# Turning a layer's output rows: DMA transposes of two f16 halves in place of TensorE transposes

## The diff under test

The finished f32 row tile is split into two f16 row tiles, the high half by ScalarE and the low half by VectorE, and two DMA transposes on SyncE's queue write them into `H_hi` and `H_lo`. The two halves have two buffers each. TensorE's transposes, their identity matrix and their PSUM areas are gone. The last tile is split and turned in halves of 512 channels: four transposes, issued behind the last store, and the layer's end waits for them. The size of the scratch for DMA descriptors is set to 1024.

```diff
+        h16 = [m.sb("h_rows_hi", [P, 2, D], F16), m.sb("h_rows_lo", [P, 2, D], F16)]
...
                 def load_row(s):
                     if s >= 4:
                         sp.wait_ge(s_st[s % 4], 16 * (s // 4))
-                        sp.wait_ge(s_tr, 2 * (s - 4) + 2)
+                        sp.wait_ge(s_tl, s - 3)
...
+                def turn_row(s):
+                    n, at = n_of(s), first_of(s)
+                    for H, x, done in ((H_hi, h16[0], s_th), (H_lo, h16[1], s_tl)):
+                        sp.wait_ge(done, s + 1)
+                        sp.dma_start_transpose(H[:, :, at:at + n], x[0:n, s % 2]).then_inc(s_tr[s % 2], 16)
+
+                def turn_last_row():
+                    for h in range(2):
+                        for H, x, done in ((H_hi, h16[0], s_th), (H_lo, h16[1], s_tl)):
+                            sp.wait_ge(done, LAST + h + 1)
+                            sp.dma_start_transpose(H[:, 4 * h:4 * h + 4, first_of(LAST):L],
+                                                   x[:, LAST % 2, h * 512:h * 512 + 512]).then_inc(s_tr[LAST % 2], 16)
...
+                    if s >= 2:
+                        turn_row(s - 2)
                     if s == LAST - 2:
                         sp.wait_ge(s_mm, 2 * (LAST - 3))
                         for dst, src in next_loads:
                             ahead.load(sp, dst, src)
                 store_row(LAST)
+                turn_last_row()
                 for q in range(4):
                     sp.wait_ge(s_st[q], 16 * len(range(q, NS, 4)))
+                sp.wait_ge(s_tr[0], turned(LAST) + 32)
+                sp.wait_ge(s_tr[1], turned(LAST - 1))
...
+                def high_row(s):
+                    n = n_of(s)
+                    if s >= 2:
+                        act.wait_ge(s_tr[s % 2], turned(s - 2))
+                    if s < LAST:
+                        act.wait_ge(s_h, s + 1)
+                        nc.scalar.activation(h16[0][0:n, s % 2], tile(s), ACT.Copy).then_inc(s_th, 1)
...
                 for s in range(NS + 2):
+                    if s >= 2:
+                        high_row(s - 2)
...
-                    if s >= 2:
-                        n, at = n_of(s - 2), first_of(s - 2)
-                        for h in range(2):
-                            act.wait_ge(s_tr, 2 * (s - 2) + h + 1)
-                            nc.scalar.activation(H_hi[:, 4 * h:4 * h + 4, at:at + n],
-                                                 turned(s - 2, h).rearrange("p (k n) -> p k n", k=4)[:, :, 0:n],
-                                                 ACT.Copy).then_inc(s_th, 1)
...
-                def transposes(s):
-                    n = n_of(s)
-                    for h in range(2):
-                        if s == LAST:
-                            pe.wait_ge(s_lh, h + 1)
-                        elif h == 0:
-                            pe.wait_ge(s_h, s + 1)
...
-                        for q in range(4):
-                            c = (4 * h + q) * P
-                            mm = nc.tensor.transpose(turned(s, h)[:, q * P:q * P + n], tile(s)[:, c:c + P], ident[0:n, 0:n])
-                        mm.then_inc(s_tr, 1)
...
+                def low_row(s):
+                    n = n_of(s)
+                    if s >= 2:
+                        dve.wait_ge(s_tr[s % 2], turned(s - 2))
+                    if s < LAST:
+                        dve.wait_ge(s_th, s + 1)
+                        nc.vector.tensor_tensor(h16[1][0:n, s % 2], tile(s), h16[0][0:n, s % 2], ALU.subtract).then_inc(s_tl, 1)
...
-                for s in range(NS + 2):
+                for s in range(NS):
+                    if s >= 2:
+                        low_row(s - 2)
...
+                low_row(LAST - 1)
+                low_row(LAST)
...
-    nc = bacc.Bacc("TRN2", target_bir_lowering=False, num_devices=1)
+    nc = bacc.Bacc("TRN2", target_bir_lowering=False, num_devices=1, dynamic_dma_scratch_size=1024)
```

More of the change, by code:

```diff
@@ L251, in conv_layer @@
         part = some[:, :].rearrange("p (h n) -> p h n", h=2)
-        small = m.sb("first_sums_ident", [P, P])
+        small = m.sb("first_sums", [P, P])
         fsum = small[:, :].rearrange("p (k n) -> p k n", k=KT)
-        ident = small[:, :]
+        h16 = [m.sb("h_rows_hi", [P, 2, D], F16), m.sb("h_rows_lo", [P, 2, D], F16)]
         prm = m.sb("prm", [P, KT * NPRM])
@@ L266, in conv_layer @@
         po = [[pj[2 * b + h] for h in range(2)] for b in range(2)]
-        pt = [acc[:, HALF + 512 * h:HALF + 512 * h + 512] for h in range(2)]
-        last_pt = [acc[:, 512 * h:512 * h + 512] for h in range(2)]
         M16 = C.bitcast(F16)
@@ L288, in conv_layer @@
         s_vec, s_bv = m.sem("vectors_loaded"), m.sem("bias_loaded")
-        s_ones, s_id, s_eps, s_bias = m.sem("ones_set"), m.sem("ident_set"), m.sem("eps_set"), m.sem("bias_scaled")
+        s_ones, s_eps, s_bias = m.sem("ones_set"), m.sem("eps_set"), m.sem("bias_scaled")
         s_in = [m.sem(f"rows_loaded{q}") for q in range(4)]
@@ L296, in conv_layer @@
         s_lg, s_lh = m.sem("last_times_g"), m.sem("last_h_done")
-        s_tr, s_th, s_tl = m.sem("transposed"), m.sem("h_hi_done"), m.sem("h_lo_done")
+        s_th, s_tl = m.sem("h_hi_done"), m.sem("h_lo_done")
+        s_tr = [m.sem("even_rows_turned"), m.sem("odd_rows_turned")]
         c_sq, c_pm, c_pe = m.sem("c_squared"), m.sem("c_sums_of_groups"), m.sem("c_square_sums_of_groups")
@@ L452, in in_two, with turned @@
             return ap.rearrange("p (a n) -> p a n", a=2)
-        def turned(s, h):
-            return (last_pt if s == LAST else pt)[h]
+        def turned(s):
+            return 32 * (s // 2 + 1)
         def n_of(s):
@@ L753, in silu @@
                                          bias=col(k, PRM_NB)).then_inc(c_sl, 1)
+                def high_row(s):
[5 more added lines that the diff above has]
+                        nc.scalar.activation(h16[0][0:n, s % 2], tile(s), ACT.Copy).then_inc(s_th, 1)
+                    else:
+                        for h in range(2):
+                            c = slice(h * 512, h * 512 + 512)
+                            act.wait_ge(s_lh, h + 1)
+                            nc.scalar.activation(h16[0][:, s % 2, c], tile(s)[:, c], ACT.Copy).then_inc(s_th, 1)
                 def high(T, k):
@@ L1016, in _ @@
                 add_products(U, 7, n_products(U))
[L1017 to L1021, removed]
                 add_bias(0)
@@ L1117, in _ @@
                     row_part(0, h, range(4, KT)).then_inc(s_mm, 1)
-                for s in range(1, NS + 2):
+                for s in range(1, NS):
                     if s < NS:
@@ L1131, in _ @@
                                 group_sums(SUMS[s, h])
[L1132 to L1136, removed]
                     if (s, 1) in SUMS:
@@ L1276, in _ @@
                 taps(last + 11, last + 15)
+                def low_row(s):
[5 more added lines that the diff above has]
+                        nc.vector.tensor_tensor(h16[1][0:n, s % 2], tile(s), h16[0][0:n, s % 2], ALU.subtract).then_inc(s_tl, 1)
+                    else:
+                        for h in range(2):
+                            c = slice(h * 512, h * 512 + 512)
+                            dve.wait_ge(s_th, LAST + h + 1)
+                            nc.vector.tensor_tensor(h16[1][:, s % 2, c], tile(s)[:, c], h16[0][:, s % 2, c],
+                                                    ALU.subtract).then_inc(s_tl, 1)
                 def last_taps():
@@ L1310, in _ @@
                                                 ALU.mult).then_inc(s_nm, 1)
[L1311 to L1317, removed]
                     if s == LAST:
```

## The computation

```python
def conformer_mixer(h, ...):
    a, ga, z = jnp.split(h @ w_in + b_in, 3, axis=-1)
    c = depthwise_causal_conv(a * sigmoid(ga)) + b_dw      # 31 taps
    c = silu(layer_norm(c))
    return (c * silu(z)) @ w_out + b_out

y = conformer_mixer(h, ...)
h = layer_norm(DN_ALPHA * h + y, post_ln_g, post_ln_b)     # h1: the layer's output rows
# the next layer (gla_mixer) starts with h @ w_in, and also adds DN_ALPHA * h to its result
```

## Where the time went without the edit

| | us |
|---|---|
| time, median of 3 (2349.47 to 2354.4) | 2352.4 |
| span of the profiled execution | 2351.6 |
| TensorE busy in the span | 2283.4 (97%) |
| VectorE busy | 1458.2 (62%) |
| ScalarE busy | 1126.6 (48%) |
| GpSimd busy | 877.4 (37%) |
| a row tile's 512 KB store near the end of the layer, issue to landing (`h_rows<-cv_w_z`) | 2.8 |
| SyncE's time to issue that store | 0.32 |

### Its profile

How to read it: one execution, slowest core, us unless ns; L and a number is a source line. 1 busy time by engine, 2 the same in 40 slices (tenths; PEclk the granted TensorE clock), 3 DMA queues, 4 the chain that set the end, 5 groups by cost and what they waited for, 6 DMA issues and landing times. The chain is left out here.

```text
span 2351.6 us, 35219 instructions
## 1 busy us (share of the span) xinstructions
PE 2283.4 (97%) x13534; PEld 1174.9 (50%) x13534; DVE 1458.2 (62%) x2401; ACT 1126.6 (48%) x2182; POOL 877.4 (37%) x672
## 2 busy tenths in 40 slices
PE   8999999998998999999999998999899999999998
PEld 4555555543444455555555554444555555444443
DVE  6999999977555244545445446677377776245422
ACT  7766665586763234435334344233266665333211
POOL 3988888877894111111101110444033333000000
PEclk9999999999999999999999998999999999999999
DMA  5011111034334400100100012223200000102222
GB/s 210 28 45 46 46 46 31 21 123 133 111 126 149 90 1 5 55 1 5 54 1 6 1 54 75 78 99 108 73 10 10 20 1 1 41 19 94 77 108 90
DMA packets 54301, 134.71 MB, mean 57 GB/s; under 512 B 5423, under 2 KB 25519, under 8 KB 53112
## 3 DMA queue, kind: packets, MB, share of 16 engines
q1 hardware_dynamic: 54136, 132.46, 17.0%
HBM read 96.65 MB, written 35.80 MB: 56 GB/s over the span
## 5 line engine op out<-in xcount | busy, mean ns | idle before, releaser
L1178 DVE SCALAR_TENSOR_TENSOR cv_tap_sum<-cv_glu,cv_prm,cv_tap_sum 128x1024 f32<-128x1024 f32 x326 | 418.9, 1288 | 11.9 <-ACT cv_tap_sum L666 2.4
L931 POOL TENSOR_TENSOR mixed<-mixed,cv_tap_products 128x1024 f32<-128x1024 f32 x153 | 363.9, 2378 | 78.1 <-ACT cv_tap_products L681 62.7
L100 PE MATMUL cv_proj<-H_hi,cv_w_ga 128*128 128x416 f16 (+1 forms) x640 | 216.9, 339 | 8.3 <-DVE H_lo L1151 8.3
L101 PE MATMUL cv_proj<-H_lo,cv_w_ga 128*128 128x416 f16 (+1 forms) x640 | 216.8, 339 | 0.0
L102 PE MATMUL cv_proj<-H_hi,cv_w_ga 128*128 128x416 f16 (+1 forms) x640 | 216.8, 339 | 0.0
L100 PE MATMUL gm_vr<-gm_wvr_hi,H_hi 128*128 128x512 f16 (+1 forms) x544 | 202.8, 373 | 0.0
L101 PE MATMUL gm_vr<-gm_wvr_lo,H_hi 128*128 128x512 f16 (+1 forms) x544 | 202.8, 373 | 0.0
L102 PE MATMUL gm_vr<-gm_wvr_hi,H_lo 128*128 128x512 f16 (+1 forms) x544 | 202.8, 373 | 0.0
L1852 POOL TENSOR_TENSOR gm_q_inter<-gm_q_rel,gm_block_decays 128x512 f32<-128x512 f32 x16 | 16.8, 1048 | 441.4 <-ACT gm_block_decays L1931 406.9
L681 ACT ACTIVATE cv_tap_products<-cv_glu,cv_prm 128x1024 f32<-128x1024 f32 x138 | 151.6, 1138 | 35.8 <-POOL mixed L931 35.7
L2442 POOL TENSOR_TENSOR at_probs<-at_probs,at_rsum 128x768 f32<-128x768 f32 (+1 forms) x64 | 90.4, 1413 | 165.3 <-DVE at_rsum L2726 165.3
(11 more groups left out here) (463 smaller groups left out, 5751.5 us busy)
## 6 DMA issues: line engine op xcount, KB each, us to landing
cv_w_stage<-conv_w SPq DMA_DIRECT2D x24, 512.0 KB, 4.1
mixed<-gla_w SPq DMA_DIRECT2D x8, 1024.0 KB, 9.2
go_rows<-h_rows SPq DMA_DIRECT2D x16, 512.0 KB, 4.0
h_rows<-go_rows SPq DMA_DIRECT2D x16, 512.0 KB, 2.8
pl_sums_a<-h_rows SPq DMA_DIRECT2D x16, 512.0 KB, 3.5
out<-pl_sums_a SPq DMA_DIRECT2D x16, 512.0 KB, 2.6
cv_tap_products<-gate_z SPq DMA_DIRECT2D x24, 256.0 KB, 4.7
mixed<-xT SPq DMA_DIRECT2D x12, 416.0 KB, 8.9
```

The source lines that it names most:

```text
L100: nc.tensor.matmul(out, w_hi, x_hi, start=first, stop=False)
L101: nc.tensor.matmul(out, w_hi, x_lo, start=False, stop=False)
L931: nc.gpsimd.tensor_tensor(c_unit(U), c_unit(U), prod[:, r % 3, :], ALU.add).then_inc(s_add, 1)
L1178: nc.vector.scalar_tensor_tensor(out=acc_unit(U), in0=window(U, k), scalar=col(U // 2, k), in1=acc_unit(U), op0=ALU.mult, op1=ALU.add).the ...
```

## Forecast, written ahead of the run

TensorE was taken to set the row loop's pace, with GpSimd close behind. 12 us gained in the loop against 9 us paid at the layer's end gave about -3 us: 2349 us, range 2336 to 2388.

## On the chip

The edit cost 0.87% of the run time.

The changed kernel takes 2371.9 us (median of 4, 2371.67 to 2372.22) where the kernel before takes 2350.9 us on the same chip: 1.0087 times as long, 95% interval 1.0075 to 1.0100, by that ratio 20.5 us more. The span of its profiled execution is 2370.4 us (2351.6 before). TensorE is busy for 2269.3 us, 14 us less than before, so the work left TensorE, and the time still grew.

A forecast was written before the change was run, and what follows sets the result against it.

The forecast's parts named there:

- the loop's term: Row loop: eight transposes fewer on TensorE per tile, about 17 us for 15 tiles, of which 10 to 14, call it 12, gained.
- waits for the finished row alone: Row loop: ScalarE's 33.1 us wait for transposes behind a tile's matmuls ends; it then waits only for the finished row.
- GpSimd's slack of 1.4 us in 40: Row loop, 680 to 720 us: GpSimd busy 38.62 us, its work per tile stays, so 12 of 17 us gained.
- The layer's end: Last matmul to next layer, 11.3 us before: tile 15's split and four last transposes with landing add 8 us.
- 1 us for the clock: Layer's end: TensorE idles longer, its granted clock already 0.95 there, so another 1 us.
- the split, put at 1.3 us: Layer's end: the split of tile 15 behind the last tile's gain and bias adds some 1.3 us.
- The way to the slower side: Row loop: transposes take 6 us, not 3; two per tile need 12 us, SyncE's queue sets the pace; about 2388 us.

## Afterwards

### Why the prediction was wrong

The prediction was 2349 us, 3 us faster, from two terms: about 12 us gained in the row loop because TensorE loses eight transposes a tile, and about 9 us paid at the layer's end. The time was 2371.9 us, 20.5 us slower (0.75% to 1.0%).

**The main cause: the change put the two splits at other places in the engines' programs, and each engine, as the timeline shows it, goes through its program in order.** The high half went to the head of ScalarE's step, behind the normalization and the squares of the step before (5.5 us in the step that was looked at), and the low half to the head of VectorE's step, where it waits for the high half. VectorE stood there 15 times for 60.4 us in all, with the next channels' normalization behind it (in that step the subtraction waited 6.4 us, and the normalization went on at its end, at 590.77 us); ScalarE's silu then waited 22.1 us for that (4.5 before), GpSimd's gating 29.0 us for the silu (9.1 before), and TensorE 17.5 us in one piece before its sums over normalized channels, where it had stood for 8.2 us before. With all DMA transposes taken out and this order kept, the kernel was still slower by 13.4 us (2367.0 us), and the loop's last matmul started at the same time (758.78 against 758.63 us). With the DMA transposes out and the splits back at the places that the copy from PSUM and the subtraction had before, it took 2348.9 us, 0.9994 of the time before (0.9985 to 1.0003), no difference, and the last matmul started at 742.37 us. The place is worth 14.8 us, give or take 4. How much of it is the high half's move and how much the low half's was not separated.

**The step that failed is the loop's term: "I count 10 to 14 us of the 17 as gained, call it 12".** The prediction took eight transposes a tile from TensorE, about 17 us in all, and let some of it go to GpSimd's pace. The loop's last matmul came 13.6 us later instead of some 12 earlier; 9.7 of these were there when the loop's matmuls went on after the one long wait (600.51 us, 590.82 before). The prediction saw a wait end (ScalarE's 33.1 us for transposes behind a tile's matmuls) and wrote that ScalarE "waits for the finished row alone". It did not ask what stands behind the moved instructions in their own engines' programs, although the diff shows both moves. Even in the order of before the term was too large: with the transposes gone from TensorE, no DMA transposes, and the subtraction still reading PSUM, the kernel took 2342.7 us, 8.5 us gained.

**That GpSimd's slack of 1.4 us in 40 would limit the gain** didn't come into play in the change: its busy time from 680 to 720 us fell from 38.62 to 32.03 us, as it waited for its input. With the order of before, no DMA transposes and the subtraction reading PSUM it was busy for 39.61 us of that stretch, so there the limit may well have held; no run tests it. But a nearer look at GpSimd would have paid. The subtraction for the low half used to read PSUM and one SBUF operand and now reads two from SBUF, and it runs beside GpSimd's work on the rows. In the order of before and without DMA transposes that operand alone cost 7.1 us (2348.9 against 2342.7 us), of the 8.5 that were to be had. No term of the prediction held it.

**The layer's end was right in size, and in part by luck.** It was put at 8 us for the split and the four last transposes, and 1 us for the clock. From the last matmul to the next layer it took 20.7 us instead of 11.3, 9.3 us more. 7.0 of these lie behind the last residual sum, with the split and the transposes. They are the transposes: with the splits in place and no DMA transposes the whole end took 11.2 us, so the split, put at 1.3 us, made it no longer. The other 2.3 us no term held: the last tile's rows of the residual landed late, and GpSimd waited 7.0 us for them (2.8 us without the transposes). The 1 us for the clock would fall behind this stretch and was not separated. The granted clock from 756 to 800 us was 0.73, where it had been 0.93: TensorE was idle for most of the time until the next layer began at 779.3.

**The way to the slower side was named, at 2388 us, by another cause:** transposes of 6 us each that make SyncE's queue set the pace. "Slower" had the largest chance, 0.40, and the range reached far enough to hold the time, but the loop's loss that fills it was not foreseen. The transposes landed in 4.1 us (median of 32), and in the changed order they did not pace the loop: it ended at the same time without them. The queue did matter in another way. With the splits put back to the places of before and the transposes kept, the kernel took 2372.1 us, no better than the change. SyncE issued the high half's transpose and then stood waiting for the low half (8.3 us in one step) in front of loads that GpSimd needed. With each pair issued one step later, the kernel took 2360.2 us, 12.0 us less. So the loop has two troubles, and the second steps in where the first is mended: putting the splits back alone moved the ratio only from 1.0087 to 1.0079, inside both intervals.

The next layer started 22.9 us later and the span grew by 18.8 us. Why 4.1 us came back in later layers wasn't traced.

### What to carry to other kernels

When an instruction moves to another engine or another place, write down what stands behind it in that engine's program, and who waits for that; a wait that disappears in one engine can come back larger as a wait at the head of another, and a DMA queue that waits on a semaphore is such a program too. A repair that shows nothing does not refute its theory while a second trouble can take over: take the suspected part away whole, under both orders, before judging. And when an operand moves from PSUM to SBUF, look for what runs beside the instruction on GpSimd.

### What the runs showed of the hardware

**A VectorE subtraction with both operands in SBUF and a GpSimd multiplication or addition hold each other up.** With the splits put back to the places of before and the transposes kept (start, length, instruction):

```profile
579.79 2.35 POOL L1000 TENSOR_TENSOR cv_w_stage<-cv_w_stage,cv_edge 128x1024 f32<-128x1024 f32 x1
...
581.19 2.03 DVE L1282 TENSOR_TENSOR cv_h_rows_lo<-cv_w_z,cv_h_rows_hi 16x1024 f16<-16x1024 f32 x1
582.22 3.23 POOL L1002 TENSOR_TENSOR cv_w_stage<-cv_w_stage,cv_edge 128x1024 f32<-128x1024 f32 x1
```

In order of time: the subtraction starts beside a GpSimd instruction and takes 2.03 us, where it takes 1.20 with its first operand in PSUM; the next GpSimd instruction starts while the subtraction runs and takes 3.23 us. With the operand in PSUM and no transposes the same three read:

```profile
579.13 2.36 POOL L1008 TENSOR_TENSOR cv_w_stage<-cv_w_stage,cv_edge 128x1024 f32<-128x1024 f32 x1
...
580.54 1.20 DVE L1288 TENSOR_TENSOR cv_h_rows_lo<-cv_tap_sum,cv_h_rows_hi 16x1024 f16<-16x1024 f32 x1
581.57 2.36 POOL L1010 TENSOR_TENSOR cv_w_stage<-cv_w_stage,cv_edge 128x1024 f32<-128x1024 f32 x1
```

The Trainium skill, "SBUF — State Buffer", section "SBUF: two separate sides", says that a VectorE instruction with two SBUF inputs and a GpSimd instruction that reads SBUF take a shared pair of ports one at a time, each for the whole instruction, and that the later one is blocked. By that rule the later of two that overlap is lengthened by what is left of the earlier, and the trace agrees: the overlaps are 0.95 and 1.0 us, and the subtraction takes 0.8 us more, the GpSimd instruction behind it 0.9 us more.

Over more tiles, in the kernels without DMA transposes: with the first operand in SBUF, four 128x1024 subtractions took 2.12 us on average and four of GpSimd's bias additions 3.00 us; with that operand in PSUM and nothing else changed, the subtractions took 1.21 us and the additions 2.36 us.

**A DMA transpose costs SyncE some 1.25 us to issue.** Those of 128 rows and 1024 elements and the last four of 512 took 1.23 to 1.26 us at the least, and some of those in the loop up to 4.7 us; a row tile's store took 0.32 us before. Landing took 2.2 to 8.7 us in the changed kernel, by the high halves' group of issues (duration ns min/median/max, first and last start) and the line of landings of all 32 from the loop:

```profile
L544 SPq DMA_TRANSPOSE H_hi<-cv_h_rows_hi x16: 1227/1256/3933, 571.0 to 766.8; - x16
...
DMA to landing us min/median/max: 2.2/4.1/8.7
```

The last four, of 128 KB each, landed in 2.5 to 3.4 us.

The Trainium skill, "Advanced Engine Details and Errata", section "X-Bar Transpose (TRN2)", says that transpose DMAs on trn2 are as fast as regular ones. The trace doesn't show it so: 256 KB turned within SBUF landed in 4.1 us at the median, where the same kernel's row stores, 512 KB each but the first, landed in 3.1 us, though the two kinds go to different memories and the loads of the moment differ.
